# Merged attention stage: order of the first loads, preparation of linear attention inside the step loop, value products on both halves of the array

## The chip, the cores and the metric

The kernel runs as one program on the 8 NeuronCores of one Trainium2 chip. Each core computes an eighth of the queries (every eighth position) and repeats the shared work. The metric is the device time of the slowest core, in microseconds (us). The cores exchange nothing, so one core's trace tells the story.

## The reference

One layer of a hybrid encoder, for 2048 new positions of a prompt stream and 32 new positions of a running stream:

```
h = rmsnorm(x);  z = h @ w_in            # one projection feeds both kinds of heads
softmax heads (8, width 64): softmax(q.k/8 + c[t] - c[s], causal) @ v     # c = cumsum(log forget gate)
  running stream: the same over 4096 cached rows and the 32 new ones
linear heads (4, key 64, value 128): S_t = diag(alpha_t) S_{t-1} + k_t^T v_t,  o_t = q_t S_t
x += concat(softmax heads, rmsnorm(o) * swish gate) @ w_out
x += swiglu(rmsnorm(x));  y = rmsnorm(x)
```

It returns the outputs, the new keys, values and gates, and the final linear states. All is float32.

## The kernel before

Three stages run one after another: `project` (input projection), `attend` (both kinds of attention), `merge_and_ffn`. The change is in `attend` alone, which fills about 475 to 862 us of the profiled span.

**The work of `attend`.** Engines are programmed separately, each with its own list in order, and semaphores tie them. All five lists run over the same loop `for step in range(NSTEP)` with 59 steps; `fox_at(step)` says what each step holds:

- *Softmax heads.* Each of the 8 heads has six slots (`CHUNKS`), one 128 x 512 block of scores each. Slot n is scored in step n (`score`, L1435, L1436, and L1438 for masked blocks), copied and its row maximum taken by VectorE in the same step (`peak`, L1183), exponentiated by ScalarE four steps later (`exp`, L1072), turned over by TensorE seven steps later (`turn`, L1453) and copied back by ScalarE (`take_turned`, L1078), and multiplied with the values eight steps later (`times_v`, L1467). The score blocks alternate between two PSUM banks (`SB`), so `score(n)` waits for `peak(n-2)`. The turned block has one PSUM bank.
- *Value products.* `times_v` takes 64 value columns as weights (64 of the array's 128 columns) and writes PSUM partitions 0 to 63 of one bank. The first four groups of a head hold two blocks of keys, the last two hold four. A float32 product shows as two records in the trace, so a head has 32 and the stage 256.
- *Head boundary.* In step 8 + 6(h+1), that is steps 14, 20, ..., 56, VectorE copies the finished head out of PSUM (`take`, L1196). The next head's first `times_v` waits for that copy. Then TensorE turns the output over (`rows_of`, L1477), which also waits until ScalarE has emptied the bank of turned blocks (`pt_full`, L1078), VectorE scales it (`norm`, L1212), and only then may the next `turn` start.
- *Linear heads.* 17 chunks (one of 32 positions, sixteen of 128) run at ticks: `tick_at(t)` = TICK0 + 3t with TICK0 = 6. A tick does `scores` (L1493, L1501) and a step later the `outputs` of the chunk before (L1520, L1521, L1527); VectorE masks and sums in between (`weigh`) and updates the state (`update`). Chunks belong to groups of 256 positions. A group is prepared in three parts: VectorE makes arguments (`arguments`, L1232 to L1261), ScalarE exponentiates (`exps`, L1088), GpSimd multiplies (`decayed`, L1035, L1039), then VectorE makes `queries` (L1275). Groups 2 and up are prepared in steps `PREP_AT`; with TICK0 = 6 their three parts fall on steps that leave 3, 5 and 1 when divided by 6. Groups 0 and 1 are prepared ahead of the loop.
- *Cache of the running stream.* `score_cache` (L1543) in steps 2, 4, ..., 18 with `sum_suffix` (L1315) and `bias` (L1326, L1332) on VectorE; one long exponential (L1151) in step 19; turning in steps 20 to 28; value products (L1570, 32 records a step, weights of 8 columns on four column groups of the array) in steps 29 to 37.

**Loads.** SyncE issues them in program order, stalls when its queue is full, and then follows the loop. Ahead of the loop it issues: gates of groups 0 and 1, head 0, pick/q/mask, head 1, values of heads 0 and 1, the queries of the running stream, cached gates, two cache blocks, values of the linear heads, new keys, values of heads 2 and 3, a third cache block. The gates of group 2 (L933) come with step 0.

**Ahead of the loop on VectorE** stand `arguments` of groups 0 and 1, the first two `low_q` (L1170), the product for the output gate and `queries` of both groups; the first `peak` comes behind them.

Of the kernel before, what the change touches and what calls it, by code (L numbers as in the profile page):

```python
# [23 lines left out]
NCORES = 8  # L24
# [730 lines left out]
TICK0 = 6  # L755
# [7 lines left out]
PREP_AT = {tick_at(2 * g - 5) + 2 * i: (g, i) for g in range(2, NGROUP) for i in range(PARTS)}  # L763
# [12 lines left out]
def attend(nc, d):  # L776
    with ExitStack() as ctx:
# [4 lines left out]
        ones = sb("ones_l", [P, P])  # L782
        eps = sb("eps_l", [P, 1])
# [9 lines left out]
        ot = sb("ot", [HD, OP])  # L793
# [33 lines left out]
        kx = sb("kx", [P, GBUF, NEX, 2, GRP])  # L827
        eq = sb("eq", [P, NQX, 2, GRP // NCORES])
# [80 lines left out]
        def _(sp):  # L909
# [41 lines left out]
            load_gates(0)  # L951
            load_gates(1)
# [13 lines left out]
            for i in range(2):  # L966
                load_cache(i)
            load_values(0)
            sp.dma_start(st[:, 0], d["state"]).then_inc(st_in, 16)
            load_values(1)  # L970
            sp.dma_start(kn[:], d["new_kT"][:, SEQ:NTOK].rearrange("(k p) t -> p k t", p=P)).then_inc(n_in, 16)
            load_head_values(1)
            load_cache(2)
# [37 lines left out]
        def _(pool):  # L1011
# [15 lines left out]
            pool.memset(s[:], 0.0).then_inc(filled, 1)  # L1027

# [11 lines left out]

            pool.wait_ge(c_in, 48)
            for g in range(2):
                for part in range(PARTS):
                    decayed(g, part)
            pool.memset(qx[:, 2], 0.0).then_inc(filled, 1)
# [5 lines left out]
        def _(act):  # L1051
            act.dma_start(gr[:], d["grT"].rearrange("(h p) t -> p h t", p=P)).then_inc(r_in, 16)
            act.dma_start(gn[:], d["gla_norm_g"]).then_inc(r_in, 16)
            act.dma_start(later, d["later"]).then_inc(later_in, 16)
            act.dma_start(later_s[:], d["later_s"]).then_inc(l_in, 16)
            act.wait_ge(filled, 13)
            for k in range(HEADS // 2):
                act.dma_start(s[QPAD * k:QPAD * k + 2 * ON, PAST:PAST + NEW], d["kb_new"][2 * k:2 * k + 2].rearrange("h m k -> (h m) k")).then_inc(nb_in, 16)

# [20 lines left out]
            def exps(g, part):  # L1080
                b, kbuf, (tok, n) = g % 2, g % GBUF, tokens(g)
                m = n // NCORES
                act.wait_ge(args_set, PARTS * g + part + 1)
                if g >= GBUF and part == 0:
# [38 lines left out]
            act.wait_ge(r_in, 32)  # L1123
# [878 lines left out]
```

## Time and profile before

| | us |
|---|---|
| median of 3 runs (1120.42 to 1177.14) | 1120.71 |
| the profiled execution's own time | 1125.54 |
| span of its slowest core (core 7) | 1124.0 |
| spans of its cores | 1106.4 to 1124.0 |
| TensorE busy, share of the span | 936.1, 83% |
| VectorE, ScalarE, GpSimd busy | 498.2, 355.0, 244.0 |

The profiled execution took 4.8 us more than the median. Times of the trace are counted from the first instruction of the core. "Busy" of TensorE is the union of its matrix records. The granted clock is given as a share of 2.4 GHz: 1.0 is 2.4 GHz, 0.5 is 1.2 GHz.

### The profile page before, as it was taken

To read this page: it belongs to the slowest core of one execution; us is meant where nothing else is said; L and a number is where in the kernel's file an instruction comes from. 1 tells how busy PE (TensorE), PEld (TensorE's weight loads), DVE (VectorE), ACT (ScalarE), POOL (GpSimd) and SP (SyncE) were. 2 spreads that over 40 slices of the span, in tenths; PEclk is the share of its full clock that TensorE was granted. 3 is DMA by queue.
4 is the path that set the end of the run, shared out by engine and by line. 5 is a ranking of instruction groups with operands and counts; after the bars stand their busy time and mean duration, and the time that the engine had idled before them with its cause. 6 is when DMAs were issued, how large, how long until landed. Compare 5 with 4: busy or idle time off the path is not lost. (4 is left out here: it accounts for less than half of the span.)

```text
span 1124.0 us, 16095 instructions; the slowest of 8 cores (1106.4 to 1124.0 us)
## 1 busy us (share of the span) xinstructions
PE 936.1 (83%) x5528; PEld 774.4 (69%) x5528; DVE 498.2 (44%) x798; ACT 355.0 (32%) x580; POOL 244.0 (22%) x117
## 2 busy tenths in 40 slices
PE   0699998999999999704589788988893879999995
PEld 0697686677678678701257576766673869999995
DVE  2831563542640371025665435344412457777422
ACT  2522221401421431120333434233311544444431
POOL 2440021200110120133222122222000414444440
PEclk9999999999999999955686689676665889999998
DMA  9113314213213524198963545620004626556611
GB/s 291 59 31 95 118 58 150 66 68 140 85 68 104 178 76 142 46 224 194 254 176 111 122 102 143 215 48 20 20 1 133 252 83 195 174 183 225 210 54 39
DMA packets 60975, 139.18 MB, mean 124 GB/s; under 512 B 10304, under 2 KB 29520, under 8 KB 55984
## 3 DMA queue, kind: packets, MB, share of 16 engines
q1 hardware_dynamic: 58432, 127.48, 38.0%
q10 hardware_dynamic: 2464, 10.66, 3.0%
q8 instruction: 47, 0.77, 0.3%
q14 instruction: 32, 0.26, 0.1%
HBM read 108.77 MB, written 29.35 MB: 123 GB/s over the span
## 5 line engine op out<-in xcount | busy, mean ns | idle before, releaser
L1860 PE MATMUL ps_ffn<-h,wsp_n 128*128 128x260 f32 x1056 | 130.3, 286 | 4.7 <-DVE h L1807 4.6
L1860 PEld LDWEIGHTS ps_ffn<-h,wsp_n 128*128 128x128 f32 x1056 | 129.6, 190 | 5.9 <-issue 5.8
L697 PE MATMUL ps_project<-h_high,w_high 128*128 128x512 f32 (+2 forms) x320 | 118.7, 371 | 2.0 <-POOL h_low L385 2.0
L1686 POOL TENSOR_TENSOR wsp_n<-wraw_n,wsp_n 128x1024 fp32r<-128x1024 f32 (+1 forms) x34 | 88.0, 2587 | 144.2 <-ACT wsp_n L1728 144.2
L697 PE MATMUL ps_project<-h_high,w_low 128*128 128x512 f32 (+2 forms) x320 | 117.2, 366 | 0.0
L697 PE MATMUL ps_project<-h_low,w_high 128*128 128x512 f32 (+2 forms) x320 | 116.8, 365 | 0.0
L1035 POOL TENSOR_TENSOR kx<-kx,kr 128x1024 f32<-128x1024 f32 (+1 forms) x27 | 61.5, 2283 | 223.9 <-ACT kx L1088 223.9
L697 PE MATMUL ps_project<-w_high,h_high 128*128 128x512 f32 (+1 forms) x272 | 107.1, 394 | 0.0
L385 POOL TENSOR_TENSOR h_low<-x_raw,h_high 128x2048 fp32r<-128x2048 f32 (+2 forms) x10 | 42.5, 4249 | 295.6 <-ACT h_high L425 295.6
L697 PE MATMUL ps_project<-w_low,h_high 128*128 128x512 f32 (+1 forms) x272 | 106.0, 390 | 0.0
L697 PE MATMUL ps_project<-w_high,h_low 128*128 128x512 f32 (+1 forms) x272 | 106.0, 390 | 0.0
L1728 ACT ACTIVATE wsp_n<-wraw_n 128x1024 fp32r<-128x1024 f32 (+1 forms) x68 | 76.9, 1133 | 52.5 <-PE ps_ffn L1860 52.3
L1435 PE MATMUL ps_attend<-ka,qa 128*128 128x512 f32 x48 | 29.7, 619 | 56.9 <-DVE qb L1170 34.3
L697 PEld LDWEIGHTS ps_project<-h_high,w_high 128*128 128x128 f32 x320 | 68.2, 213 | 10.9 <-issue 2.5
L697 PEld LDWEIGHTS ps_project<-h_low,w_high 128*128 128x128 f32 x320 | 68.4, 214 | 8.0
L697 PEld LDWEIGHTS ps_project<-h_high,w_low 128*128 128x128 f32 x320 | 68.0, 213 | 8.1
L1686 DVE TENSOR_TENSOR wsp_n<-wraw_n,wsp_n 128x1024 fp32r<-128x1024 f32 (+1 forms) x34 | 45.6, 1345 | 53.3 <-ACT wsp_n L1728 53.3
L1467 PE MATMUL ps_attend<-pt,va 128*64 128x256 f32 (+15 forms) x256 | 55.7, 362 | 15.9 <-DVE ot L1196 15.9
L1860 PE MATMUL ps_ffn<-a,wsp_n 128*128 128x260 f32 x528 | 65.7, 285 | 0.0
L1860 PEld LDWEIGHTS ps_ffn<-a,wsp_n 128*128 128x128 f32 x528 | 64.3, 188 | 0.4
L697 PEld LDWEIGHTS ps_project<-w_high,h_high 128*128 128x128 f32 (+1 forms) x272 | 49.8, 183 | 17.7 <-issue 6.1
L1789 DVE TENSOR_TENSOR a<-act_in,a 128x260 fp32r<-128x260 f32 x22 | 52.8, 2398 | 18.0 <-ACT a L1762 17.1
(196 smaller groups left out, 1537.7 us busy)
## 6 DMA issues: line engine op xcount, KB each, us to landing
w_raw<-in_w_in SPq DMA_DIRECT2D x24, 512.0 KB, 12.5
wraw_n<-in_w_gate SPq DMA_DIRECT2D x22, 512.0 KB, 3.5
wraw_n<-in_w_up SPq DMA_DIRECT2D x22, 512.0 KB, 5.0
wraw_n<-in_w_down SPq DMA_DIRECT2D x16, 704.0 KB, 4.7
x_raw<-in_x_all ACTq DMA_DIRECT2D x8, 1024.0 KB, 8.9
cache<-in_cache_k SPq DMA_DIRECT2D x8, 1024.0 KB, 13.5
cache<-in_cache_v SPq DMA_DIRECT2D x8, 1024.0 KB, 6.9
out_new_kT<-stage SPq DMA_DIRECT2D x16, 256.0 KB, 3.3
```

The lines of the kernel that those rows point to most:

```text
L385: pool.tensor_tensor(xs_view(i, h_ring[LO]), xs_view(i, x_raw), xs_view(i, h_high).bitcast(F32), ALU.subtract).then_inc(h_lo, 1)
L697: last = pe.matmul(out, lhs, rhs, start=k == 0 and m == 0, stop=k == KD - 1 and m == 2)
L1035: pool.tensor_tensor(x, x, kr[:, b:b + 1, :, 0:n].to_broadcast([P, 2, 2, n]), ALU.mult).then_inc(kx_step, 1)
L1435: pe.matmul(out, qa[:, b, rows], ka[:, b, cols], start=True, stop=False)
L1467: last = pe.matmul(ps[0:HD, B_FO, first:OP], va[:, (h // 2) % 2, key, (h % 2) * HD:(h % 2 + 1) * HD], pt[:, m % 2, base + first:base + OP] ...
L1686: return e.tensor_tensor(wsp[:, t % SPLIT, LO, 0:k], wraw[:, t % RAW, 0:k], wsp[:, t % SPLIT, HI, 0:k].bitcast(F32), ALU.subtract)
L1728: act.activation(wsp[:, t % SPLIT, HI, 0:k], wraw[:, t % RAW, 0:k], ACT.Copy).then_inc(w_hi, 1)
L1789: dve.tensor_tensor(a2[:, LO, n], act_in[:, n % 2], a2[:, HI, n].bitcast(F32), ALU.subtract).then_inc(a_lo, 1)
L1860: last = pe.matmul(bank(t), wsp[:, t % SPLIT, w, k], rhs, start=i == 0 and k == 0 and m == 0, stop=(kind != "down" or i == 1) and k == dep ...
```

## The change

Four things move or alter, all in `attend`:

1. **Order of loads.** Head 0 and pick/q/mask go first, then the gates of group 0, values of heads 0 and 1, gates of group 1, values of the linear heads and the state, and then head 1. The third cache block goes ahead of the new keys. ScalarE issues `later` first.
2. **Preparation in steps.** Groups 0 and 1 are prepared in steps 0 to 5 (`FIRST_PREP`), with their queries in steps 3 and 7. `split_q` and `low_q` of head 1 move into step 2, the output gate's sigmoid and product into steps 3 and 4. The sigmoid's scratch is a slice of `kx` instead of `pexp`, so `peak(0)` no longer waits for it; ScalarE waits for it ahead of group 2.
3. **Ticks three steps later, cache six steps later.** TICK0 is 9, so NSTEP is 62, and the three parts of groups 2 and up fall on steps that leave 0, 2 and 4 when divided by 6. Cache scores take steps 8 to 24, the long exponential step 25, turning 26 to 34, cache values 35 to 43. The last three linear ticks fall on steps 54, 57 and 60: `scores` of the last chunk in step 57, `outputs` of the last two in steps 58 and 61. The softmax heads keep their steps.
4. **Two halves of the array.** Even key blocks write PSUM partitions 0 to 63, odd ones 64 to 127. `take` copies 128 partitions, and `rows_of` multiplies with `fold` (two identities above each other) instead of a 64 x 64 identity, which adds the halves. GpSimd makes `fold` once.

```
-TICK0 = 6
+TICK0 = 9
...
-QUERIES_AT = {tick_at(2 * g - 5) + 6: g for g in range(2, NGROUP)}
+FIRST_PREP = {3 * g + i: (g, i) for g in range(2) for i in range(PARTS)}
+PREP_AT = {**FIRST_PREP, **{tick_at(2 * g - 5) + 2 * i: (g, i) for g in range(2, NGROUP) for i in range(PARTS)}}
+QUERIES_AT = {3: 0, 7: 1, **{tick_at(2 * g - 5) + 6: g for g in range(2, NGROUP)}}
+GATE_SIG_AT = 3
-SCORES_AT = {2 + 2 * c: c for c in range(NCC + 1)}
-SEXP_AT = 3 + 2 * NCC
+SCORES_AT = {8 + 2 * c: c for c in range(NCC + 1)}
+SEXP_AT = 9 + 2 * NCC
...
-        ot = sb("ot", [HD, OP])
+        ot = sb("ot", [P, OP])
...
-            load_gates(0)
-            load_gates(1)
             load_head(0)
...
+            load_gates(0)
+            load_head_values(0)
+            load_gates(1)
+            load_values(0)
+            sp.dma_start(st[:, 0], d["state"]).then_inc(st_in, 16)
             load_head(1)
-            load_head_values(0)
+            load_values(1)
...
-            for i in range(2):
+            for i in range(3):
                 load_cache(i)
...
+            pool.tensor_tensor(fold[:], ident[:, 0:HD], ident[:, HD:P], ALU.add).then_inc(filled, 1)
...
-                if n == 0:
-                    dve.wait_ge(gate, 1)
...
-                dve.tensor_copy(ot[:], ps[0:HD, B_FO, 0:OP]).then_inc(ot_full, 1)
+                dve.tensor_copy(ot[:], ps[:, B_FO, 0:OP]).then_inc(ot_full, 1)
...
-                    first = key * P // NCORES
+                    first = key * P // NCORES if key > 1 else 0
                     base = j * len(tiles) * P - tiles[0] * P
-                    last = pe.matmul(ps[0:HD, B_FO, first:OP], va[:, (h // 2) % 2, key, (h % 2) * HD:(h % 2 + 1) * HD],
-                                     pt[:, m % 2, base + first:base + OP], start=key == 0, stop=key == KT - 1)
+                    half = slice(key % 2 * HD, (key % 2 + 1) * HD)
+                    last = pe.matmul(ps[half, B_FO, first:OP], va[:, (h // 2) % 2, key, (h % 2) * HD:(h % 2 + 1) * HD],
+                                     pt[:, m % 2, base + first:base + OP], start=key < 2, stop=key >= KT - 2)
...
-                    last = pe.matmul(ps[:, B_PT, q_ * HD:(q_ + 1) * HD], ot[:, q_ * P:(q_ + 1) * P], ident[0:HD, 0:HD], start=True, stop=True)
+                    last = pe.matmul(ps[:, B_PT, q_ * HD:(q_ + 1) * HD], ot[:, q_ * P:(q_ + 1) * P], fold[:], start=True, stop=True)
```

## Rows read from the trace of the kernel before

**Rows 1.** The page: span, granted clock in 40 slices, two of the costliest groups.

```profile
span 1124.0 us, 16095 instructions; the slowest of 8 cores (1106.4 to 1124.0 us)
...
PEclk9999999999999999955686689676665889999998
...
L1435 PE MATMUL ps_attend<-ka,qa 128*128 128x512 f32 x48 | 29.7, 619 | 56.9 <-DVE qb L1170 34.3
...
L1467 PE MATMUL ps_attend<-pt,va 128*64 128x256 f32 (+15 forms) x256 | 55.7, 362 | 15.9 <-DVE ot L1196 15.9
```

**Rows 2.** Busy time by stretch: start:end, length, engines in order, PEclk, DMA share, GB/s.

```profile
541.00:584.70 43.70, 36.51 (x210) 23.03 (x211) 32.27 (x69) 18.03 (x40) 13.48 (x6) 0.75 0.73 196
623.50:662.10 38.60, 30.67 (x195) 24.74 (x193) 15.06 (x49) 17.22 (x35) 8.16 (x4) 0.78 0.48 110
662.10:697.60 35.50, 32.17 (x274) 25.31 (x273) 15.35 (x46) 13.19 (x32) 8.15 (x4) 0.81 0.38 98
736.60:771.00 34.40, 29.81 (x173) 23.12 (x171) 17.00 (x53) 12.45 (x28) 8.16 (x4) 0.75 0.08 22
```

**Rows 3.** What TensorE waited for from 560 to 806 us: total, times, longest.

```profile
PE ps_attend L1467 <- DVE ot L1196: 15.9, 6, 4.4
PE ps_attend L1477 <- ACT pt L1078: 9.2, 5, 5.0
```

**Rows 4.** Timeline of one head boundary (start, length, engine, line; idle before it).

```profile
737.30 0.69 DVE L1246 TENSOR_TENSOR ex<-bown,bs 128x512 f32<-128x512 f32 x1
738.51 0.51 DVE L1256 TENSOR_TENSOR eq<-bown,bs 128x32 f32<-128x32 f32 x4
739.37 0.41 DVE L1196 COPY ot<-ps_attend 64x256 f32<-64x256 f32 x1
739.93 1.48 PE L1467 MATMUL ps_attend<-pt,va 128*64 128x256 f32 x4 [2.58 <-DVE ot L1196]
741.67 0.57 ACT L1078 ACTIVATE pt<-ps_attend 128x512 f32<-128x512 f32 x1
742.49 1.08 PE L1477 MATMUL ps_attend<-ident_f,ot 64*128 64x64 f32 x4 [1.09 <-ACT pt L1078]
744.19 1.09 PE L1453 MATMUL ps_attend<-ident_f,pexp 128*128 128x128 f32 x4 [0.61 <-DVE mix_f L1212]
```

**Rows 5.** Timeline of TensorE: products of 64-column weights, each with what follows.

```profile
690.06 0.93 PE L1467 MATMUL ps_attend<-pt,va 128*64 128x128 f32 x8
690.92 1.06 PE L1570 MATMUL ps_attend<-cache,s 128*8 128x128 f32 x32
...
694.19 0.66 PE L1527 MATMUL ps_attend<-vs,kdt 128*64 128x128 f32 x8
694.77 0.50 PE L1435 MATMUL ps_attend<-ka,qa 128*128 128x512 f32 x1
...
815.82 1.92 PE L1467 MATMUL ps_attend<-pt,va 128*64 128x256 f32 x4
817.67 1.11 PE L1477 MATMUL ps_attend<-ident_f,ot 64*128 64x64 f32 x4
...
848.35 1.12 PE L1527 MATMUL ps_attend<-vs,kdt 128*64 128x128 f32 x8
849.40 1.97 PE L1616 MATMUL ps_attend<-ident_f,mix_f 128*128 128x128 f32 x8
```

**Rows 6.** Steps 32 and 33 on core 2 and on core 7, columns as in rows 2.

```profile
693.60:710.10 16.50, 13.03 (x137) 10.00 (x135) 9.07 (x27) 5.52 (x12) 3.42 (x2) 0.90 0.95 301
...
697.60:718.90 21.30, 17.82 (x138) 13.50 (x136) 9.00 (x27) 6.08 (x14) 5.65 (x3) 0.68 0.74 235
```

**Rows 7.** Timeline: VectorE at the start, ScalarE's long exponential.

```profile
505.97 4.85 DVE L1256 TENSOR_TENSOR eq<-bown,bs 128x32 f32<-128x32 f32 x4
540.58 0.76 DVE L1232 TENSOR_TENSOR ex<-bs 128x256 f32<-128x256 f32 x2 [12.54 <-DMA bs<-scratch_gsum]
628.12 3.72 ACT L1151 ACTIVATE s<-s,sntop 128x4128 f32<-128x4128 f32 x1
```

More of the change, by code:

```diff
@@ L782, in attend @@
         ones = sb("ones_l", [P, P])
+        fold = sb("fold", [P, HD])
         eps = sb("eps_l", [P, 1])
@@ L1039, in decayed @@
                     pool.tensor_tensor(x, x, q[:, :, q0:q0 + m].unsqueeze(3).to_broadcast([P, 2, m, NCORES]), ALU.mult).then_inc(kx_ready, 1)
+            pool.memset(qx[:, 2], 0.0).then_inc(filled, 1)
             pool.wait_ge(c_in, 48)
[L1042 to L1045, printed above, removed]
             for step in range(NSTEP):
@@ L1051, in _ @@
         def _(act):
+            act.dma_start(later, d["later"]).then_inc(later_in, 16)
             act.dma_start(gr[:], d["grT"].rearrange("(h p) t -> p h t", p=P)).then_inc(r_in, 16)
             act.dma_start(gn[:], d["gla_norm_g"]).then_inc(r_in, 16)
-            act.dma_start(later, d["later"]).then_inc(later_in, 16)
             act.dma_start(later_s[:], d["later_s"]).then_inc(l_in, 16)
-            act.wait_ge(filled, 13)
-            for k in range(HEADS // 2):
-                act.dma_start(s[QPAD * k:QPAD * k + 2 * ON, PAST:PAST + NEW], d["kb_new"][2 * k:2 * k + 2].rearrange("h m k -> (h m) k")).then_inc(nb_in, 16)
             def split_q(h):
@@ L1083, in exps @@
                 act.wait_ge(args_set, PARTS * g + part + 1)
+                if g == 2 and part == 0:
+                    act.wait_ge(gate, 1)
                 if g >= GBUF and part == 0:
@@ L1121, in norm_out @@
                                    scale=1.0 / GV, bias=eps[:]).then_inc(rooted, 1)
-            act.wait_ge(r_in, 32)
-            act.activation(pexp[:, 0, 0:GH * OWN].rearrange("p (h t) -> p h t", h=GH), gr[:], ACT.Sigmoid).then_inc(sig, 1)
-            for part in range(PARTS):
-                exps(0, part)
             split_q(0)
-            for part in range(PARTS):
-                exps(1, part)
-            split_q(1)
+            act.wait_ge(filled, 13)
+            for k in range(HEADS // 2):
+                act.dma_start(s[QPAD * k:QPAD * k + 2 * ON, PAST:PAST + NEW], d["kb_new"][2 * k:2 * k + 2].rearrange("h m k -> (h m) k")).then_inc(nb_in, 16)
             for step in range(NSTEP):
@@ L1267, in queries @@
                 if g == 2:
-                    dve.wait_ge(filled, 14)
+                    dve.wait_ge(filled, 15)
                 if g >= GBUF:
@@ L1347, in _ @@
             dve.memset(eq[:], 0.0).then_inc(zeroed, 1)
[L1348 to L1350 removed]
             dve.wait_ge(later_in, 16)
             dve.tensor_copy(mask16[:], later).then_inc(mask_set, 1)
[L1353 to L1364 removed]
+            low_q(0)
+            dve.wait_ge(zeroed, 2)
             for step in range(NSTEP):
@@ L1377, in _ @@
                     norm(h)
-                if step % NFC == 2 and 2 <= step // NFC + 1 < HEADS:
+                if step % NFC == 2 and step // NFC + 1 < HEADS:
                     low_q(step // NFC + 1)
@@ L1381, in _ @@
                     arguments(*PREP_AT[step])
+                if step == GATE_SIG_AT:
+                    dve.wait_ge(filled, 13)
                 if step in QUERIES_AT:
                     queries(QUERIES_AT[step])
+                if step == GATE_SIG_AT + 1:
+                    dve.wait_ge(sig, 1)
+                    dve.tensor_tensor(gr[:], gr[:], sig_tmp, ALU.mult).then_inc(gate, 1)
+                    dve.tensor_scalar(gn[:], gn[:], GK ** -0.5, None, ALU.mult).then_inc(gate, 1)
+                if step == 6:
+                    dve.memset(s[:, 0:1], 0.0).then_inc(suffix, 1)
                 if step + 1 in SCORES_AT and SCORES_AT[step + 1] < NCC:
@@ L1588, in _ @@
                     if step == TICK0:
-                        pe.wait_ge(filled, 13)
+                        pe.wait_ge(filled, 14)
                     scores(TICK_OF[step])
```

27 lines of the change are left out of this document (6 added, 21 removed).

## The prediction

> **What bounds the kernel now.** I read the page first, then busy time by stretch, then TensorE's waits, then timelines. On the page TensorE is the busy engine, but its granted clock is full only in the stages before and after; in the attention stage the slices stand at 5 to 9 tenths [rows 1]. Over the stretches from 541 us on, TensorE is busy 30 to 36 of some 34 to 44 us, VectorE 15 to 32, ScalarE 12 to 18 [rows 2]. So from 541 us TensorE's list sets the pace, at a mean clock of 0.75 to 0.81. Before 541 it mostly waits: the group of first score products stood idle for 56.9 us, 34.3 of them ahead of the very first product [rows 1].
>
> Where TensorE waits after 560 us is concentrated. Seven head boundaries hold nearly all of it: 15.9 us until the finished head is copied out of PSUM and 9.2 us until ScalarE has emptied the bank of turned blocks [rows 3]. The timeline shows why [rows 4]: VectorE's list has the third part of a preparation (five rows from 737.30 to the copy at 739.37, 2.1 us) ahead of `take`, and ScalarE, which waits for that same part, reaches the copy of turned blocks at 741.67 only. TensorE starts the new head's values at 739.93 after 2.58 us of idle time, turns the head over at 742.49 after 1.09, and the next block at 744.19 after 0.61. A head takes 34 to 39 us.
>
> The clock belongs to the same places. Two cores ran the same two steps behind the same boundary, core 2 in 16.50 us at a clock of 0.90, core 7 in 21.30 at 0.68 [rows 6]. That is 4.8 us for a boundary behind which the clock falls from 2.4 to 1.2 GHz.
>
> **The change, part by part.** The sum is made against the profiled execution, 1125.5 us, of which 1124.0 is the span.
>
> *Value products.* 256 records, 55.7 us busy [rows 1]. All went through one half of the array. Products that already alternate between the halves exist: the state products of the linear heads. At 2.4 GHz eight of these with 128 columns each take from 694.19 to the next start at 694.77, 0.58 us for 1024 columns, while eight value records (128 down to 80 columns, 832 in all) take 0.86 us [rows 5]. Per column that is 0.57 ns against 1.03. At 1.2 GHz it is 1.05 us for 1024 columns against 1.85 us for 992 (four records on two key blocks), 1.03 ns against 1.86 [rows 5]. Both ratios are 0.55, the cost of entering and leaving the group included. 55.7 x 0.45 is 25; the groups with few columns are held by their weight loads, and the 32 records of 8-column weights in 0.99 us [rows 5] show only that these can go down to 31 ns each, so I take 22. The first group of a head (1.48 us) ends before ScalarE's copy at 741.67 would let TensorE go on [rows 4]; its gain, 0.67 us at seven boundaries, is waiting, so some 18 lie on the path. Bounds 0 (every group is followed by an answer of another engine that comes no sooner) and 25.
> The row shows 1.8 times for two halves. The Trainium skill, TensorE: Matmul & The Clock Gate, Part 3, measures 2.38 times for three column tiles, 0.79 of the ideal; two halves at that share would give 1.6 times, an estimate from that page, which makes 21 us of the 25. The measured pair decides here.
>
> *Additions at no cost:* key block 1 now starts at column 0 (16 more columns in two records a head, 256 in all, 0.3 us by the rates above); `take` on 128 instead of 64 partitions keeps its free size (0.41 us, [rows 4]); `rows_of` keeps its 64 columns; `fold` is one GpSimd operation before anything needs it, hidden by the loads.
>
> *Head boundaries.* With TICK0 = 9 the third part no longer stands in the step before the boundary but three steps away; in the boundary step itself the short second part comes behind `take`, `peak` and `norm`. VectorE then needs only the peak, the state update and the copy, while TensorE turns a block and scores a block. What stays is the hand-over itself, like the 0.61 us ahead of 744.19 [rows 4], twice. So about 1.4 us remain of 4.3 [rows 4]: 2.9 us each at the four boundaries (steps 32 to 50) with neither cache scores nor the long exponential in them, 12 us. At steps 14 and 20 VectorE now carries cache scores as well (32.27 us busy in the 43.7 us that now hold them, [rows 2]); I count 0.5 us each. At step 26 the long exponential of 3.72 us [rows 7] stands ahead of ScalarE's copy as it did at step 20, and stays. Sum 13; bounds 0 and the 25.1 of [rows 3].
>
> *Clock.* If a boundary's idle time shrinks from 4.3 to 1.4 us, the fall behind it may not come. The price is 4.8 us each [rows 6]; six boundaries, 29 us at most. Core 2's row shows that the waits alone don't decide, since it had the same ones and kept its clock, so I take a third, 9. Bounds -10 (two falls more than now) and 34 (all six, and 5 for the last heads).
> The Trainium skill, same page, Part 1, says that the default state is throttled and that activity releases it. The trace agrees in direction (core 2 against core 7), but the page speaks against the change too: work pressed into less time leaves TensorE less to do. By that rule the gain of this term could have the other sign, which is the third rival.
>
> *Start.* The first product waited 34.3 us [rows 1], behind the preparation of two groups; now only head 0's own loads and two short splits stand ahead of it. That wins almost nothing: VectorE's list was held until 540.58, 12.54 us, by the gates of group 2 [rows 7], whose load has the same bytes ahead of it after the change. It is then held there in step 6 instead of step 3, with the peaks of three more steps done, but two cache blocks fewer. I count 3 us gained; bounds -8 and 12. The upper one is that wait as a whole, the lower one the collision at 505.97, where four small operations took 4.85 us against 0.51 elsewhere [rows 4, 7] beside GpSimd's products, twice.
>
> *Tail.* `scores` of the last chunk and `outputs` of the one before it now run behind the last head. The work is the same, the waits have no softmax work beside them: one hand-over like 2.58 or 1.09 us [rows 4]. 3 us lost; bounds 0 and 6. Cache steps and their loads, moved six steps later, stay covered by TensorE's list; without that cover a step would wait for VectorE, as counted in rival 2.
>
> Sum: 18 + 13 + 9 + 3 - 3 = 40. From 1125.5 that gives 1085.5; the median lies 4.8 lower, so **1081 us**.
>
> **Rivals.**
> (1) *The clock holds.* The boundaries no longer trigger the fall, and the later stretch without cache work, now partly filled by cache values up to step 43, keeps 2.4 GHz as well. For: core 2 [rows 6], clock 0.90 behind a boundary with the same waits. Against: core 7's clock stands at 5 to 8 tenths in most slices of the stage [rows 1]. 29 + 5 instead of 9: 1056 us.
> (2) *The gain is refilled.* VectorE becomes the last: parts one and three now stand around the ticks where `weigh` and `queries` are due, GpSimd's products stretch them as at 505.97 [rows 7], and the value products only wait earlier. For: 32 of 43.7 us busy at the start [rows 2]. Against: 15 of 35 later. Value products 9, boundaries 3, the rest nothing: 12 less, 1109 us.
> (3) *Slower: the clock falls oftener.* Place: the steps between boundaries, which now run at 2.4 GHz. A mean of 0.78 over 38.6 us [rows 2] is about 21 us of 2.4 GHz a head. The same work at 1.2 GHz takes 1.8 times as long (1.86 against 1.03 ns, [rows 5]), 17 us more a head, 100 for six. The gain of 40 is gone once 40% of those stretches are lost; at 70% it is 1081 + 70 = 1150. For: shorter products leave more idle time. Against: these stretches have none now, and the columns streamed stay the same.
> (4) *The halves do not overlap*, because two products on two key blocks accumulate in one bank where the state products write fresh columns. Then the 18 falls away: 1099 us.
>
> **How the numbers follow.** Forecast 0.58, rivals 0.17, 0.16, 0.05 and 0.04. The range is 1053 to 1110: it takes in rivals 1, 2 and 4 at their centres and leaves out half of what lies beyond the first two and all of the third, about 0.18. Within 2% is within 22 us of 1120.7, about what a measurement can tell from no change. Faster by over 2% (below 1098) are most of the forecast (0.54), rival 1 (0.17) and bits of 2 and 4 (0.03): 0.74. Slower is rival 3 and a tail of 2: 0.06. The rest, 0.20, is the same.
>
> **What would show it.** Value products: the group L1467 at 30 to 36 us instead of 55.7, pairs of records starting together. Boundaries: the wait of value products for `ot` below 6 us in all and of the turning for `pt` at about 5, nearly all at one boundary. Clock: a mean above 0.80 in the heads' stretches. Start: the first score's wait down from 34.3 to about 20 us, and VectorE still waiting for `bs` to about 537 us. Tail: at most 3 us of new waits behind the last head. Wrong would be a mean clock under 0.7, waits of TensorE for VectorE in most steps, or value products above 45 us.

## The result, and the profile after

The changed kernel takes 1130.1 us (median) against 1120.7 before; the ratio is 1.0078, 95% interval 1.0051 to 1.0105. It is slower by 0.8%, within 2%, and lies 20 us above the upper end of the range that was forecast. Here and below times are medians of all runs, while ratios and intervals leave out runs in a slower state of the chip (three of the ten of `one_half`), so where the two differ the ratio counts. Its profiled execution took 1127.6 us, the span 1126.0.

The page of the changed kernel (slowest core, core 1), lines as in [rows 1]:

```profile
span 1126.0 us, 16097 instructions; the slowest of 8 cores (1105.8 to 1126.0 us)
...
PE 937.3 (83%) x5528; PEld 776.8 (69%) x5528; DVE 498.7 (44%) x798; ACT 356.5 (32%) x581; POOL 243.7 (22%) x118
...
PEclk9999999999999999955675668985555889999998
```

The group of value products, which [rows 1] shows at 55.7 us, is now too small to be listed, and yet TensorE's busy time is what it was (936.1 us before). The clock row says where it went: in the attention stage the slices at 5 or 6 tenths are ten as in [rows 1], but seven of them are 5s where there were three, and four 5s stand in a row at the end of the stage.

Three stretches of the changed kernel, columns as in [rows 2]:

```profile
470.00:541.00 71.00, 14.37 (x34) 7.21 (x36) 29.99 (x61) 16.50 (x30) 20.88 (x24) 0.52 0.92 205
541.00:770.00 229.00, 206.56 (x1420) 150.34 (x1418) 114.61 (x303) 83.04 (x186) 52.71 (x25) 0.72 0.49 135
770.00:865.00 95.00, 65.85 (x333) 55.82 (x332) 28.66 (x73) 19.69 (x43) 3.66 (x4) 0.54 0.07 19
```

Below, "the stage" is attention, from the first load of its data to the first load of the next stage's input. All the rest of the time is the same in every kernel of one chip. The first table is worked out from the records of all cores, each figure the median over eight; it cuts the stage at the starts of the score products of steps 8, 14 and 46. "Idle" is TensorE's idle time between its products, "value" the advance (from one start to the next, without idle time) of the value products, "others" that of all other products but those of `mask` with `ident`.

```
             stage  to 8  8-14  14-46  from 46   idle  clock  value  others
before       379.3  76.0  35.2  201.5   66.5     68.3  0.71   51.3   211.9
changed      385.8  65.6  31.0  198.0   92.9     79.3  0.64   33.6   235.9
```

Four readings. The value products did lose 18 us. All other products, which are the same in number and shape, take 24 us more, at a mean granted clock of 0.64 against 0.71. Idle time grew by 11 us. And from step 46 on the stage takes 26 us more, which is all of the 10 us gained at the start and 4 + 3 us in the middle, and more.

That the 24 us are the clock's can be read product by product. For each core the other products of `one_half` (the changed kernel with whole value products, told below) and of the changed kernel were matched in order, and likewise those of the kernel before and of `halves_only`. Products that ran at the same clock in both kernels of a pair take the same, within 0.3 us in all over some 1040 to 1120 products. Nearly all of the difference (21 and 24 us, means over the cores) comes from the 292 and 267 that ran at 2.4 GHz without halves and at 1.2 GHz with them (26 to 27 us more), less the 69 and 40 that went the other way (6 and 3 us).

TensorE's waits of the changed kernel on core 1: total, times, longest. First 541 to 770 us, then 770 to 865:

```profile
PE ps_attend L1444 <- ACT pt L1075: 10.3, 7, 2.8
PE ps_attend L1459 <- DVE ot L1192: 3.9, 5, 1.3
```

```profile
PE ps_attend L1573 <- ACT ex L1119: 5.4, 4, 2.0
PE ps_attend L1444 <- ACT pt L1075: 5.1, 4, 3.1
PE ps_attend L1459 <- DVE ot L1192: 4.0, 1, 4.0
```

The wait for `ot` fell from 15.9 us [rows 3] to 3.9 up to 770 us, as forecast, and with one more of 4.0 behind it to 7.9 in all, where under 6 had been forecast. In its place stands one of the turn (L1444) for `pt`, which [rows 3] doesn't have. Its timeline (start, length, idle time before it):

```profile
671.63 0.51 DVE L1252 TENSOR_TENSOR eq<-bown,bs 128x32 f32<-128x32 f32 x4
...
672.68 1.06 ACT L1087 ACTIVATE kx<-ex 128x1024 f32<-128x1024 f32 x1 [4.77 <-DVE ex L1257]
...
674.10 0.26 ACT L1154 ACTIVATE s<-ps_attend 128x128 f32<-128x128 f32 x1
674.25 0.71 ACT L1069 ACTIVATE pexp<-pexp,ntop 128x512 f32<-128x512 f32 x1
674.50 1.09 PE L1547 MATMUL ps_attend<-ident_f,s 128*128 128x128 f32 x4 [1.95 <-ACT s L1154]
...
674.96 0.58 ACT L1075 ACTIVATE pt<-ps_attend 128x512 f32<-128x512 f32 x1
...
675.68 1.09 PE L1444 MATMUL ps_attend<-ident_f,pexp 128*128 128x128 f32 x4
```

ScalarE waits 4.77 us for the third preparation part on VectorE, does its 1.06 us exponential, and only then copies out what TensorE waits for. The pattern of [rows 4] has moved three steps on.

Behind the last heads the new trouble is the norm ladder (VectorE and TensorE in turns over four sums), which `tick_at(13) + 1` has moved from step 46 to step 49, right ahead of the boundary of step 50:

```profile
801.22 1.34 DVE L1334 RECIPROCAL ex<-ex 128x192 f32<-128x192 f32 x1
...
803.19 0.36 DVE L1339 TENSOR_TENSOR oT<-oT,gr 128x192 f32<-128x192 f32 x1
803.47 0.42 DVE L1192 COPY ot<-ps_attend 128x256 f32<-128x256 f32 x1
...
804.03 1.12 PE L1459 MATMUL ps_attend<-pt,va 128*64 128x256 f32 x4 [4.00 <-DVE ot L1192]
```

At the start the wait is the one that the prediction named. VectorE of core 1, 500 to 600 us:

```profile
DVE ex L1228 <- DMA bs<-scratch_gsum: 19.2, 1, 19.2
```

### The profile page after: what moved, and what is told of

Read it like the earlier page. It is cut to its first block and busy times, and to the rows that moved or that the text cites. A ratio compares the mean times of both kernels' runs of the same rounds, so it can differ in the third digit from the quotient of the medians.

```text
span 1126.0 us, 16097 instructions; the slowest of 8 cores (1105.8 to 1126.0 us)
## 1 busy us (share of the span) xinstructions
PE 937.3 (83%) x5528; PEld 776.8 (69%) x5528; DVE 498.7 (44%) x798; ACT 356.5 (32%) x581; POOL 243.7 (22%) x118
## 5 line engine op out<-in xcount | busy, mean ns | idle before, releaser
L1039 POOL TENSOR_TENSOR kx<-kx,kr 128x1024 f32<-128x1024 f32 (+1 forms) x27 | 59.1, 2188 | 226.8 <-ACT kx L1087 226.8
L1444 PE MATMUL ps_attend<-ident_f,pexp 128*128 128x128 f32 x192 | 43.5, 369 | 43.7 <-ACT pt L1075 35.1
L1444 PEld LDWEIGHTS ps_attend<-ident_f,pexp 128*128 128x128 f32 x192 | 29.6, 187 | 64.9 <-issue 64.6
L1678 DVE TENSOR_TENSOR wsp_n<-wraw_n,wsp_n 128x1024 fp32r<-128x1024 f32 (+1 forms) x34 | 45.7, 1346 | 55.7 <-ACT wsp_n L1720 55.7
L1179 DVE TENSOR_SCALAR_CACHE_REDUCE pexp<-ps_attend 128x512 f32<-128x512 f32 x48 | 32.9, 686 | 65.6 <-PE ps_attend L1429 64.7
```

What stands on the lines that cost most here:

```text
L1039: pool.tensor_tensor(x, x, kr[:, b:b + 1, :, 0:n].to_broadcast([P, 2, 2, n]), ALU.mult).then_inc(kx_step, 1)
L1179: dve.tensor_scalar(pexp[:, h % 2, 512 * i:512 * (i + 1)], ps[:, n % SB, :], 1.0, None, ALU.mult, ALU.max, accum_out=tops[:, h % 2, i:i + ...
L1444: last = pe.transpose(ps[:, B_PT, col:col + P], src, ident[:])
L1678: return e.tensor_tensor(wsp[:, t % SPLIT, LO, 0:k], wraw[:, t % RAW, 0:k], wsp[:, t % SPLIT, HI, 0:k].bitcast(F32), ALU.subtract)
```

## The experiments

Three theories stood against each other, besides the schedule's own losses. **A**: halves and schedule do what was forecast, and other steps lose it (the new wait, the tail). **B**: shorter products between the same waits leave TensorE less to do, so it is granted less clock. **C**: VectorE and ScalarE set the pace, and a shorter product only waits longer. **P** came later: two products at once on the array cost clock by themselves. Ratios are against the kernel before on the same chip, medians in us; stretches as in the table above.

**Halves alone** on the kernel before (the edits of `times_v`, `take`, `rows_of`, `fold`):

```diff
-                    first = key * P // NCORES
-                    last = pe.matmul(ps[0:HD, B_FO, first:OP], va...
+                    first = key * P // NCORES if key > 1 else 0
+                    half = slice(key % 2 * HD, (key % 2 + 1) * HD)
+                    last = pe.matmul(ps[half, B_FO, first:OP], va...
```

> The kernel before with one part of the change alone: the products of even keys write the upper 64 rows of the array's output, those of odd keys the lower 64, `ot` has 128 rows, and the product that turns it back adds the two (`fold`). Order of loads, preparation and all steps are those of before. Theory A (the halves do what the forecast said, the schedule lost it again): the group of value products falls from about 53 us of TensorE's advance to about 34, and the time falls by most of that, to 1102 to 1110 us. Theory B (the shorter products are paid back by the clock: the engine idles more and is granted less): the group falls as much, but the mean granted clock of the stage falls from 0.70 to about 0.66, and the time is 1117 to 1128 us. Theory C (VectorE or ScalarE sets the end of a head anyway): the clock stays at 0.70, TensorE's idle time between products grows by 15 us or more, and the time is 1117 to 1123 us.

**The schedule alone**: the changed kernel with this one edit taken back.

> The changed kernel with the value products on one half of the array again, as before (`ot` of 64 rows, turned back by the identity); loads, order and steps are those of the changed kernel. Theory A (the halves bring 18 us and the schedule costs 28): 1142 to 1152 us. Theory B or C (the halves bring nothing in this schedule, because clock or other engines take it back): 1127 to 1134 us; under B the mean granted clock of the stage is higher than in the changed kernel (0.66 to 0.70), under C it stays at 0.66 and the idle time of TensorE is smaller by 15 us.

```
              time    ratio (interval)          stage  idle  clock  value  others
halves_only   1133.4  1.0074 (1.0042, 1.0105)   393.9  72.4  0.63   34.5   237.0
one_half      1123.4  0.9957 (0.9911, 1.0003)   372.8  74.5  0.70   51.5   212.0
```

A falls for the halves: alone they make the old kernel slower by 0.7%. B's direction holds both ways, but both times lie outside B's ranges, by more than B had reckoned. With halves the others cost 236 to 237 us, without them 212, in either schedule; the value products save 17 to 18, and their saving costs 24 to 25. The schedule alone is worth no more than the measurement tells, but its stretches are not equal: 65.2, 30.0, 189.9 and 89.3 us, so 11 + 5 + 12 gained and 23 lost from step 46 on. The page of `halves_only`:

```profile
PEclk9999999999999999856676577765555889999998
```

**What the halves do behind a wait.** Steps 21 and 22 lie behind a boundary at which the clock has fallen in all of these kernels. The same two steps, columns as in [rows 2]: kernel before (core 7), `halves_only` (core 4), and `halves_pad` (core 2), which is told next.

```profile
640.60:650.00 9.40, 9.40 (x56) 6.86 (x55) 6.05 (x14) 4.49 (x12) 2.36 (x1) 0.78 0.00 0
```

```profile
642.00:654.30 12.30, 11.92 (x55) 9.15 (x54) 6.05 (x14) 4.67 (x12) 2.35 (x1) 0.50 0.00 0
```

```profile
641.90:650.80 8.90, 8.57 (x58) 6.08 (x57) 5.93 (x14) 4.38 (x11) 2.36 (x1) 0.80 0.00 0
```

Here the clock has not fallen one time more; it returns late. Before, 2.4 GHz is back within the first of the two steps (0.78 is the mean of both); with halves both run at 1.2 GHz to the end (0.50), and take 2.9 us more with less to do. On all eight cores it is 0.50 or 0.51 there, and 0.73 to 0.79 before. The same is seen from step 8 to step 47 as a whole: the clock falls 9 times in either kernel (median of the cores), but stands at 1.2 GHz for 159 us with the halves and for 114 us before; in `halves_pad` it falls 10 times and stands there for 117 us. The two steps behind each of five boundaries (14 to 38), mean over all cores:

```
                 us of the two steps   clock
before                 10.0            0.73
halves_only            10.7            0.60
halves_pad             10.0            0.74
before_filler           9.1            0.81
halves_filler           9.9            0.68
```

The mean hides that it is not so at each of the five: at steps 14, 20 and 26 `halves_only` takes 11.2 to 12.2 us at 0.50 to 0.52 (before 8.6 to 10.6 at 0.74 to 0.79), but at steps 32 and 38 it takes 9.8 and 8.3 us against 11.0 and 10.8, at a clock no lower than before. `halves_pad` is not before's equal at each either: at step 38 it takes 11.9 us at 0.50. In `halves_filler` the cores differ: in steps 21 and 22 four stand at 0.50 or 0.51, four at 0.74 to 0.82.

**The saved time given back as other work** tells B from P:

```diff
                     times_v(v)
+                    if step < NSLOT:
+                        filler(1 + step % 2, step + 1)
...
+            def filler(n, step):
+                pe.wait_ge(topped, min(step - SB + 1, NSLOT))
+                for _ in range(n):
+                    pe.matmul(ps[:, step % SB, :], ident16[:], mask16[:, 0:512], start=True, stop=True)
```

> `halves_only` with one or two unread products (bf16, 128 by 512) right behind the value products of each step, some 70 in all, about as long together as the 18 us that the halves took off. Theory B (the clock follows how much TensorE has to do beside its waits): the stage's granted clock goes back from 0.63 to 0.68 or more, and the time to about that of the kernel before, 1118 to 1130 us, so that added work makes the kernel faster. Rival P (two products at once on the two halves of the array make the chip grant less, whatever else is done): the clock stays at 0.62 to 0.65, and the added products cost what they take at half clock, 20 to 30 us: 1145 to 1165 us.

Measured 1148.9 on a slower chip (the kernel before took 1138.4 there): ratio 1.0091, interval 1.0062 to 1.0121. The clock went from 0.63 to 0.68, steps 21 and 22 back to 8.9 us at 0.80, the others from 237.0 to 220.3 us. P falls for the clock: both products of a pair are still there, and it came back. B's time did not come for the kernel as a whole: some 19 us of added products (60 of them) were free (ratio as in `halves_only`), but not better than free, and the stage is 391.5 us. Where the products stand, though, most of it came. The edit adds them in steps 8 to 47 only. From step 8 to 46 this kernel takes 237.8 us, `halves_only` 242.7 and the kernel before 236.7. From step 46 on, where only steps 46 and 47 have any, it takes 75.3 us as `halves_only` does (75.1), at a clock of 0.52, against 66.5 at 0.71 before.

**Filling TensorE's waits.** Products that nobody reads, in the places where the changed kernel waits:

```diff
+                    if step > NFC + 2:
+                        filler({0: 8, 3: 3}.get(step % NFC, 0), step)
                     turn(m)
```

and four ahead of each sum of the first ladder.

> The changed kernel with products added whose results nobody reads: bf16, 128 by 512, eight ahead of the turn of every sixth step (the one that waits at a head's boundary), three ahead of that three steps later, and four ahead of each sum of the first norm ladder, where TensorE waited for 2 to 3 us each. They are some 100 products more. Theory B (TensorE's waits let the granted clock fall, and that is what the gain was lost to): the mean granted clock of the stage rises from 0.66 to 0.72 or more, the time at full clock grows by 30 us or more, and the time falls to 1105 to 1120 us. Rival (the clock does not follow these waits; it is the order of the work that costs): the clock stays at 0.64 to 0.67 and the time is 1132 to 1150 us, as the added products cost what they take beyond the waits.

> `filler` with more unread products: sixteen in place of eight ahead of the turn of every sixth step, four in place of three, three steps later, and six more ahead of each head's first value products, where 4.1 us of waiting for `ot` were left from 541 to 770. Theory B: the remaining falls of the clock at the heads' boundaries go, the stage's clock rises from 0.75 to 0.80, and the time falls by another 5 to 15 us, to 1090 to 1100 us. Rival (the filling is past its best: the products now cost more than the clock gives): 1104 to 1115 us.

> The kernel with loads and steps of the change, value products on one half of the array, and the same unread products as in `filler`. Theory B (the halves shorten TensorE's work, and the clock alone took that back): once the added products have kept the clock, the halves must show their gain, so this one is 12 to 20 us slower than `filler`, at 1117 to 1125 us, with a granted clock as high as there (0.74 to 0.77 in the stage). Rival (the halves bring nothing even at a kept clock, as VectorE and ScalarE set the pace between the waits): 1102 to 1110 us, and TensorE's idle time between products lies 12 us or more below that of `filler`.

> The kernel before, unchanged but for unread products (bf16, 128 by 512): three ahead of the turn and eight ahead of the value products at each head's boundary, where the wait for `ot` lies, and four ahead of each sum of the first norm ladder. Theory B (what decides is what the granted clock does at the waits, in the old kernel too): the mean granted clock of the stage rises from 0.70 to 0.74 or more, and the time falls to 1103 to 1115 us. Rival (in the old kernel the waits are so long and so few that a filling doesn't change what is granted): clock 0.68 to 0.72, 1118 to 1130 us; then the gain of `filler` needs the changed schedule.

> `before_filler` (1114.9) with the value products on the two halves. Theory B (the halves lose by the clock alone, and at filled waits it is kept): 1100 to 1110 us, clock of the stage within 0.02 of the 0.76 there. Theory C (half of what they take off becomes waiting for VectorE and ScalarE even so): 1108 to 1114 us, TensorE's idle time between products 8 us or more above the 52 there. Rival P (two products at once cost clock by themselves): 1118 to 1130 us, clock 0.72 or less.

```
                 time    ratio (interval)          stage  idle  clock  value  others
filler           1105.1  0.9822 (0.9764, 0.9881)   361.7  69.8  0.75   29.1   196.1
filler_values    1111.6  0.9879 (0.9859, 0.9898)   368.0  58.3  0.78
one_half_filler  1108.0  0.9855 (0.9827, 0.9882)   363.4  61.4  0.77   46.4   191.4
before_filler    1114.9  0.9908 (0.9877, 0.9939)   369.9  51.9  0.76   47.0   198.2
halves_filler    1139.1  1.0010 (0.9989, 1.0030)   379.7  59.7  0.70   30.6   218.0
```

`halves_filler` ran on the slower chip. `filler` is the plainest proof that the clock is a cost of its own: 104 products are added, nothing is taken away, and the kernel is 25 us faster than the changed one (29 by the ratios); the others fall by 40 us. Matched one by one, 395 of them moved from 1.2 to 2.4 GHz and gave back 39 us, and 50 moved the other way and took 4. Its page:

```profile
PEclk9999999999999999955769769896665889999998
```

More filling is past the best (`filler_values`), as far as the stage tells, which is 6 us longer; the ratios' intervals overlap. The clock rises again, to 0.78, and the added products, 24 us more of them, cost more than it returns. In the old schedule the filling works too (`before_filler`). `filler` and `before_filler` have each a twin that differs in the halves alone, and the pairs say what the halves are worth once waits are filled: in the new schedule 17 us less value products give 5 us more of the others, 8 us more idle time and 3 us more of added products, so 3 us or nothing, with overlapping intervals (C, with a little B). B's 12 to 20 us did not come. In the old schedule the halves cost 1% even with the filling, at a clock of 0.70 against 0.76: it seems that the filling at its long boundaries doesn't make up for the missing work in the steps behind them (9.9 us at 0.68 against 9.1 at 0.81 in the table above), but no run separates this. The number is P's, but P's mechanism had fallen with `halves_pad`.

**The tail and the preparation.** `ticks_early` puts the ticks back to 6, 9, 12 and leaves the rest; `prep_only` and `early_prep` put the three parts of a preparation in steps on end:

```diff
-TICK0 = 9
+TICK0 = 6
+PREP0 = 9
...
-PREP_AT = {**FIRST_PREP, **{tick_at(2 * g - 5) + 2 * i: (g, i) ...
+PREP_AT = {**FIRST_PREP, **{prep_at(g) + 3 + i: (g, i) ...
```

> The changed kernel with the ticks of the linear attention (scores and outputs of a chunk) three steps earlier, at 6, 9, 12, ... as before; its preparation, loads and the step of the norm ladder stay where the change put them. So one tick's work returns from behind the last head to the start. Theory A (the tail lost about 20 us because one tick and the ladder stand at the last heads): the stretch from step 46 to the end of the stage falls from 93 us to about 80, and the time to 1112 to 1122 us. Theory B (the length is set by how much work is done at which clock, so work moved to another place costs the same there): 1127 to 1133 us, with the start longer by as much as the tail is shorter.

> `ticks_early` with the three preparation parts of a group in three steps on end (6g-3, 6g-2, 6g-1, in place of 6g-6, 6g-4, 6g-2), so that the third, which kept VectorE and ScalarE from the turn of every sixth step, lies ahead of the tick of that step. No product is added. Theory A (the wait of the turn for `pt` at every sixth step is the preparation's): that wait falls from 10 us to under 4, and with it the falls of the clock at these steps; time 1105 to 1117 us. Theory B alone (some wait always stands ahead of a fall, wherever the preparation is): the waits move to other steps, the stage's clock stays at 0.63 to 0.68, and the time stays at 1118 to 1126 us.

> The changed kernel with one edit: the three preparation parts of a group stand in three steps on end (two steps in six between them and the tick are gone), as in `early_prep`; ticks, loads and ladder are those of the change. Theory A (the place of the preparation was what cost, alone): the 23 us between `ticks_early` (1121.1) and `early_prep` (1098.4) come here too, 1104 to 1112 us. Rival (only the earlier ticks make room for it): 1120 to 1130 us.

> `early_prep` with the first norm ladder two steps earlier, at step 47 in place of 49, so that it doesn't stand right ahead of the last head's boundary at step 50. Theory A (the ladder on VectorE delays the copy of `ot` and so this boundary; the longest wait for `ot`, 4.3 us, is this one): that wait falls to under 1.5 us, and the time by 3 to 8 us, to 1090 to 1096 us. Rival (the ladder costs the same wherever it stands): 1096 to 1101 us.

> `early_prep` with the value products on one half of the array, as before the change. Theory A (in a schedule without the new waits the halves bring part of what was forecast): 1104 to 1114 us, with the value products at 50 us of TensorE's advance against 32. Theory B (their time is paid back by the clock in any schedule, as between `one_half` at 1123.4 and the changed kernel at 1130): 1091 to 1099 us, with a stage clock of 0.70 or more against 0.67.

```
                   time    ratio (interval)          stage  to 8  8-14  14-46  from 46  idle  clock
ticks_early        1121.1  0.9970 (0.9932, 1.0009)   379.0  64.8  34.6  196.2   83.4    75.4  0.65
prep_only          1111.1  0.9876 (0.9833, 0.9920)   362.4  45.2  43.5  185.3   90.0    63.6  0.67
early_prep         1098.4  0.9758 (0.9735, 0.9782)   355.3  45.7  40.0  187.2   81.7    55.9  0.66
early_prep_ladder  1097.6  0.9748 (0.9720, 0.9776)   356.0  46.0  40.2  183.6   84.0    57.9  0.67
early_prep_one     1096.1  0.9731 (0.9701, 0.9761)   347.4  45.5  41.1  183.6   76.6    49.4  0.71
```

The earlier ticks give 9.5 us from step 46 on and cost 3.6 between 8 and 14: one tick's work belongs in the start, where TensorE idles. The preparation's new place is the largest gain of any step that was moved, 19 us with the late ticks (23 by the ratios) and 23 with the early ones, but it was argued on the wrong wait. The turn's wait for `pt` from 541 us to step 47 is still 8.7 us on core 5 of `early_prep` (11.7 in `ticks_early`, core 1), not under 4:

```profile
PE ps_attend L1449 <- ACT pt L1080: 11.7, 8, 2.7
```

```profile
PE ps_attend L1449 <- ACT pt L1080: 8.7, 10, 1.9
```

Between steps 14 and 46 the mean over all cores is 9.0 us in `ticks_early` and 9.1 in `early_prep`: it did not change. Step 8 comes 19 us sooner, but 5 of these are lost again by step 14, so that the start gives 14 us; 9 more come from 14 to 46, where other waits of TensorE shrink (idle time 20.8 to 15.9 us). With the late ticks the start gives 8 us and the middle 13. VectorE in `ticks_early`, 500 to 576 us:

```profile
DVE ex L1233 <- DMA bs<-scratch_gsum: 18.4, 1, 18.4
```

and in `early_prep` (core 5) at the same place:

```profile
524.71 0.67 DVE L1184 TENSOR_SCALAR_CACHE_REDUCE pexp<-ps_attend 128x512 f32<-128x512 f32 x1
...
536.17 0.42 DVE L1173 TENSOR_TENSOR qb<-qraw,qa 64x256 fp32r<-64x256 f32 x1 [10.79 <-ACT qa L1065]
536.51 0.68 DVE L1327 TENSOR_TENSOR s<-ps_attend,s 128x512 f32<-128x512 f32 x1
...
539.69 0.76 DVE L1233 TENSOR_TENSOR ex<-bs 128x256 f32<-128x256 f32 x2
```

The first part of group 2 now stands in step 9 and finds its data there; VectorE has peaked three more steps by then, and waits 10.8 us in place of 18.4, for the second head's queries.

The ladder's step (47 for 49) brought nothing in the time; the waits at the last heads only changed places. From step 46 on, the wait of value products for `ot` went from 4.3 to 0.1 us, the ladder's own sums wait 11.9 us for 6.2 (means of all cores). And halves against no halves, in this schedule, is 1098.4 to 1096.1: nothing for the halves, with 19 us less value products (32.9 for 51.9), 16 more of the others (227.5 for 211.4) and 6 more idle. In `early_prep_one` the clock is 0.71.

**All of it together**: `early_prep_ladder` with the filling of `filler`, and its twin with one half.

> `early_prep_ladder` with the unread products of `filler` (eight ahead of the turn of every sixth step, three three steps later, four ahead of each sum of the first ladder). Theory B (schedule and clock are two separate losses that add): the 25 us that the filling brought to the changed kernel come on top, less what it covered of the waits that are gone, so 1072 to 1086 us and a stage clock of 0.76 or more. Rival (with the waits gone the filling finds nothing to fill and costs its own time): 1092 to 1105 us.

> `all_filler` (1086.3) with the value products on one half of the array. Theory B: 1094 to 1104 us at the same clock, as the halves' 17 us are back on TensorE. Theory C (as between `filler` and `one_half_filler`, 1105.1 and 1108.0: the longer products take the place of idle time and of a slightly lower clock): 1084 to 1092 us, clock 0.01 to 0.03 higher and idle time 8 us or more lower than there.

> The kernel of `all_filler` again, beside its twin `pair_one` on the same chip, as the two were measured on different chips. If the halves are worth what the two ratios say (0.9648 against 0.9720), this one is 5 to 10 us faster than `pair_one`. Theory C (the halves' 17 us turn into idle time and a slightly lower clock): the two are within 3 us. In both cases 0.960 to 0.968 of the kernel before.

> The kernel of `all_filler_one` again, beside `pair_halves` on the same chip. If the halves are worth 5 us or more: ratio 0.970 to 0.976. Theory C: 0.962 to 0.970, with the stage's clock 0.02 to 0.04 higher and TensorE's idle time between products 4 to 8 us lower than in `pair_halves`.

```
                time    ratio (interval)          stage  idle  clock  value  others
all_filler      1086.3  0.9648 (0.9614, 0.9681)   343.0  48.5  0.75
all_filler_one  1105.7  0.9720 (0.9696, 0.9744)   343.7  44.0  0.79
pair_halves     1087.4  0.9652 (0.9621, 0.9683)   345.0  49.5  0.75   30.0   200.8
pair_one        1089.3  0.9678 (0.9644, 0.9711)   343.8  44.4  0.79   46.0   193.8
```

With the schedule mended and the waits filled the kernel takes 1086 us, 3.5% less than the one before. Its page:

```profile
span 1085.7 us, 16325 instructions; the slowest of 8 cores (1070.1 to 1085.7 us)
...
PEclk9999999999999999975688868985765989999998
```

The difference of the first two ratios was mostly the chips' (`all_filler_one` ran on the slower one). On one chip the kernel with halves is 2 us faster, with overlapping intervals, and its stage is no shorter (345.0 against 343.8), so the halves bring nothing that can be told: 16 us less value products, 7 more of the others at 0.75 against 0.79, 5 more idle, 2 to 3 more of added products. That is theory C's forecast, and B's half beside it.

## Why the prediction was wrong

*Value products, 18 us gained: the step that failed.* Their own shortening was near what was reckoned: 51.3 to 33.6 us of advance, a ratio of 0.65 where [rows 5] had 0.55 and the forecast took 22 of 55.7 us (0.61). That these 18 us equal the forecast's 18 is chance, as the forecast had taken 4 off for waiting. What failed is "some 18 lie on the path". It took the rest of TensorE's list as fixed in time. The others answered with 24 us, and the change as a whole would have been some 14 us better without this part (ratio 0.9957 against 1.0078; the stage 372.8 against 385.8 us). By the ratios the measured worth is -8 us in the old schedule, -11 where its waits are filled, -14 in the changed one, -3 in the mended one, and +3 to +4 in the new schedules with filled waits; the last two are within their intervals. The lower bound of 0 was too high: nothing in [rows 5] excluded a loss, and the third rival gave the reason for one.

*Clock, 9 us gained: the step that failed with it, with the wrong sign.* The mean in the stage went from 0.71 to 0.64, and the others' 24 us are its price. The forecast took the clock to follow the size of the waits, which did shrink at the boundaries. The runs show a second side: it does not fall oftener (9 times in either kernel), but at three of five boundaries it returned later where less work stood behind the wait (0.78, 0.50 and 0.80 in steps 21 and 22), and it stood at 1.2 GHz for 159 us in place of 114. The Trainium skill, TensorE: Matmul & The Clock Gate, Part 1, had been cited for it, as "the default state is throttled, and activity releases the throttle"; the runs agree, with 0.64 going to 0.75 by added products alone. They also show how far a busy engine can be from it: the row of `halves_only` for steps 21 and 22 has TensorE busy for 11.92 of 12.30 us, at 0.50. In the prediction a loss of clock carried the smallest chance of the rivals that keep the overlap.

*Head boundaries, 13 us gained: right in the middle, and not kept at the end.* The wait for `ot` fell from 15.9 to 3.9 us up to 770 us, and with one half the stretch from step 14 to 46 is 11.6 us shorter (201.5 to 189.9). What was late next had not been followed: 10.3 us of the turn for `pt` three steps on, from the same third part. With the lost clock 198.0 are left.

*Start, 3 us gained: too small.* The first product starts 16.4 us after the stage's first load, where it took 28.9, and VectorE is then held by `bs` as forecast (19.2 us). 10.4 us to step 8 and 4 more to step 14 are together above the upper bound of 12. Part of it is work put off: before step 8 the other products take 9.9 us where they took 16.1. Letting more of the softmax pass that wait was worth 8 to 14 us more at the start; the prediction had the wait in its rows (12.54 us in [rows 7]) as a bound, and didn't ask what stood behind it.

*Tail, 3 us lost: the third step that failed.* It measured 23 us in the schedule alone (66.5 to 89.3). Two things were missed. The moved tick was taken as "the work is the same": but it had run where TensorE was idle and now runs where the list is full, some 9.5 us by `ticks_early`. And the ladder's step is tied to the ticks by name (`tick_at(13) + 1`) and moved along, ahead of a boundary (4.00 us, and its sums at half clock); moving it alone, to step 47 of the mended schedule, brought nothing, so its share is not settled. Of the 23 us, 15 are other products (37.0 to 52.2 us, the moved tick among them, at a clock of 0.58 against 0.71) and 6.5 are idle time.

*Rivals.* The third (clock falls oftener, slower, 0.05) has the right sign and the right reason, shorter products and less clock, but not its course: the clock falls as often and stays low longer, and the price is 24 us in place of some 70. The fourth (halves don't overlap) is out. The second (gain refilled by VectorE) is what is left of the halves once the clock is held.

What stays open: why the clock returned later at three boundaries and not at the other two, and how the 23 us of the tail divide between tick, ladder and clock. That padding of the last heads as well would have brought `halves_pad` to the time of the kernel before is likely by its stretches, but was not run.

## What to carry to other kernels

In a list with waits, taking work off an engine whose granted clock moves with what it does can cost more than it saves: here 17 to 18 us taken off cost 24 to 25 elsewhere. Remove the waits first, price a shorter product together with what all others cost at the lower clock, and expect little of it even then (nothing that could be told from the noise here). Where waits must stay, a few products that nobody reads are worth trying: 104 of them took 25 us off here, and 218 took less off. And when a step of a schedule is moved, follow every step that is named after it, and ask of moved work whether it leaves a place where its engine was idle.

## What the runs showed that had not been expected

- The same other products of the stage cost 212 us of advance without halves and 236 to 237 with them, in both schedules.
- Added work of 19 us (60 products) cost nothing: ratio 1.0091 against 1.0074, with overlapping intervals.
- Two chips differ by 1.2% on the kernel before (1138.4 against 1124.6 us), and by some 10 us in the feed-forward stage (271 to 274 against 261 to 263 us); a twin must run on the same chip. The clock is a cause: on the slower chip all cores show a granted clock of 0.81 for 109 to 184 us in all, most of it in that stage and none in attention; the traces of the other chips never show it. The same 130 us (940 to 1070) on core 6 of `halves_pad` there and on core 7 of the kernel before, TensorE busy throughout in both:

```profile
940.00:1070.00 130.00, 130.00 (x977) 130.00 (x976) 87.48 (x79) 55.07 (x80) 50.19 (x21) 0.81 0.56 178
```

```profile
940.00:1070.00 130.00, 130.00 (x1076) 129.88 (x1075) 87.42 (x80) 60.48 (x82) 55.32 (x22) 1.00 0.60 194
```

- One wait of VectorE for a load, early in its list (18.4 us for `bs`), held up the softmax: with three steps of it ahead of that wait, step 8 came 19 us and step 14 came 14 us sooner.
